# B's keys are transposed once, and GpSimd copies their high halves to the other 64 partitions

**Trace summary.** How to read it: one execution, slowest core, us unless ns; L and a number is a source line. 1 busy time by engine, 2 the same in 40 slices (tenths; PEclk the granted TensorE clock), 3 DMA queues, 4 the chain that set the end, 5 groups by cost and what they waited for, 6 DMA issues and landing times.

```text
span 188.7 us, 3730 instructions; the slowest of 8 cores (185.0 to 188.7 us)
## 1 busy us (share of the span) xinstructions
PE 180.1 (95%) x1180; PEld 122.8 (65%) x1180; DVE 93.9 (50%) x183; ACT 68.1 (36%) x151; POOL 27.9 (15%) x48
## 2 busy tenths in 40 slices
PE   6599999999999999999998999999999999999893
PEld 6478887756687678878575356346844588944561
DVE  0257874868676867485112898835444000123401
ACT  3276760276343246653106526343050214100000
POOL 5100000343523000050001781010000000010000
PEclk9969999999999999999999999999999999999999
DMA  4999999999369970799999699999999999999912
GB/s 95 234 340 321 349 326 339 337 325 340 130 212 280 304 321 0 215 266 274 361 339 346 222 293 280 308 360 347 328 339 333 342 332 347 342 335 333 350 41 56
DMA packets 8259, 53.51 MB, mean 284 GB/s; under 512 B 944, under 2 KB 1200, under 8 KB 2224
## 3 DMA queue, kind: packets, MB, share of 16 engines
q1 hardware_dynamic: 7792, 52.62, 85.6%
q10 hardware_dynamic: 448, 0.66, 1.1%
HBM read 53.01 MB, written 0.26 MB: 282 GB/s over the span
## 4 chain that ended last, share of the span: by engine, by line
PE 92%; DMA 4%; ACT 1%; issue 1%; DVE 0%; ACTq 0%; DVEq 0%
PE PS L1205 12%; PE PS L1156 10%; PE PS L1383 8%; PE PS L1209 6%; PE PS L1211 6%; PE PS L1210 6%; PE PS L1217 5%; PE PS L1278 5%; PE PS L1281 4%; PE PS L1284 4%; PE PS L1161 4%; PE PS L1172 4%; DMA xw_sb<-xw 4%; PE PS L1166 2%; PE PS L1188 2%; PE PS L1365 2%
## 5 line engine op out<-in xcount | busy, mean ns | idle before, releaser
L1205 PE MATMUL PS<-ring,ho 128*64 128x512 f32 x96 | 22.8, 601 | 0.0
L1156 PE MATMUL PS<-ring,ho 128*64 128x256 f32 x160 | 18.5, 382 | 0.0
L1156 PEld LDWEIGHTS PS<-ring,ho 128*64 128x64 f32 x160 | 11.0, 137 | 6.4 <-issue 1.5
L1383 PE MATMUL PS<-WT,home_h 128*128 128x256 f32 x64 | 14.5, 382 | 0.0
L732 ACT ACTIVATE Pr<-PS,st 128x512 f32<-128x512 f32 x12 | 8.2, 686 | 17.1 <-DVE st L1011 11.6
L547 POOL TENSOR_TENSOR st<-st,half_pow 128x4 f32<-128x4 f32 (+2 forms) x11 | 14.0, 1272 | 1.6
L1383 PEld LDWEIGHTS PS<-WT,home_h 128*128 128x128 f32 x64 | 11.9, 190 | 3.1 <-issue 1.6
L1209 PE MATMUL PS<-kv_hi,hT_hi 128*128 128x512 f32 x32 | 13.0, 406 | 0.0
L815 DVE TENSOR_TENSOR kv_lo<-ring,kv_hi 128x512 fp32r<-128x512 f32 x16 | 10.6, 686 | 4.4 <-ACT kv_hi L630 3.8
L1205 PEld LDWEIGHTS PS<-ring,ho 128*64 128x64 f32 x96 | 6.3, 136 | 10.0 <-issue 9.9
L1211 PE MATMUL PS<-kv_hi,hT_lo 128*128 128x512 f32 x32 | 12.7, 396 | 0.0
(11 more groups left out here) (254 smaller groups left out, 330.1 us busy)
## 6 DMA issues: line engine op xcount, KB each, us to landing
ring<-wst SPq DMA_DIRECT2D x40, 1024.0 KB, 13.2
home_h<-wst SPq DMA_DIRECT2D x3, 1024.0 KB, 16.3
ring<-xw SPq DMA_DIRECT2D x2, 1024.0 KB, 15.5
home_kv<-wst SPq DMA_DIRECT2D x2, 1024.0 KB, 18.9
xw_sb<-xw SPq DMA_DIRECT2D x3, 512.0 KB, 9.7
misc_sb<-misc SPq DMA_DIRECT2D x1, 800.0 KB, 19.1
xw_sb<-xw SPq DMA_DIRECT2D x1, 536.0 KB, 6.9
w_sb<-w SPq DMA_DIRECT2D x1, 256.0 KB, 19.2
```

The lines of the kernel that those rows point to most:

```text
L1156: ins = pe.matmul(bank[rows_(m), 0:HB], ho[:, k, HALO:QH], w[:, o:o + HB], start=k == 0, stop=k == NK - 1)
L1205: ins = pe.matmul(bank[rows_(n), :], ho[:, k, HALO:QH], w[:, o:o + BW], start=k == 0, stop=k == NK - 1)
L1383: ins = pe.matmul(PS[:, a, i * AH * Q:(i + 1) * AH * Q], x_, WT[:, t, :, :].rearrange("p h q -> p (h q)"), start=t == 0, stop=t == NT - 1)
```

**Starting point.**

| | before |
|---|---|
| time, median of 3 runs (lowest to highest) | 189.0 us (188.81 to 189.68) |
| the profiled execution's own time | 190.22 us |
| its span on the slowest core | 188.7 us |
| TensorE matmul busy | 180.1 us, 95% |
| VectorE / ScalarE / GpSimd busy | 93.9 / 68.1 / 27.9 us |
| chain that ended last, shares | TensorE 92%, DMA 4%, ScalarE 1%, issue 1% |
| from 74 to 120 us: TensorE busy, DMA share | 45.38 of 46 us, 0.90 |
| from 120 to 180 us: TensorE busy, DMA share | 59.09 of 60 us, 0.99 |

**Reference program.**

```python
qb = rms_norm(bq.reshape(Bn, S, B_GROUPS, B_HPG, B_DK), b_q_g[l]).transpose(0, 2, 3, 1, 4)
kv = bkv.reshape(Bn, S, N_NSA_BRANCH, 2, B_GROUPS, B_DK).transpose(2, 3, 0, 4, 1, 5)
k_slc = rms_norm(kv[1, 0], b_k_g[l, 1])          # 2 groups x 512 keys x 64
k_win = rms_norm(kv[2, 0], b_k_g[l, 2])          # the same shape
...
ss = jnp.einsum('bghqd,bgqnld->bghqnl', qb, kb).astype(jnp.float32) * scale
sw = jnp.einsum('bghqd,bgkd->bghqk', qb, kw).astype(jnp.float32) * scale
```

**Change tried.** For a tile, VectorE writes each normalised key once (256 columns and not 512), TensorE makes two transposes and not four, so that the two groups' keys come to lie on partitions 0 to 63 and 64 to 127. ScalarE copies them to partitions 0 to 63 of `K1` in two instructions, and VectorE makes `K2` in two. A new step `kdup` of GpSimd copies the tile of `K1` from partitions 0 to 63 to 64 to 127. It stands four times in GpSimd's list, between `ks sw 3` and `qs aq`. B's scores wait for all four.

```diff
 POOL_ORDER = """
-    cin, osum, sums, qs bq, ks sw 0, ks sw 1, xpad, ks sw 2, ks sw 3, qs aq, xb 1, ks ak 0, ks ak 1, ks ak 2, ks ak 3, phi2,
-    ptc, oas
+    cin, osum, sums, qs bq, ks sw 0, ks sw 1, xpad, ks sw 2, ks sw 3, kdup 0, kdup 1, kdup 2, kdup 3, qs aq, xb 1, ks ak 0, ks ak 1,
+    ks ak 2, ks ak 3, phi2, ptc, oas
 """
...
+        k_doubled = sem("k_doubled")
...
+        def tr_keys(g):
+
+            return tr_bank[g * DK:(g + 1) * DK, 0:HB].rearrange("p (b s) -> p b s", b=2)
+
+        def of_group(k, half, g, t):
+
+            return k[half * DK:(half + 1) * DK, g::2, t * P:(t + 1) * P]
...
+                elif kind == "kdup":
+                    wait_hi(pool, ("ktr", "sw", a))
+                    link(pool.tensor_copy(K1[DK:P, :, a * P:(a + 1) * P], K1[0:DK, :, a * P:(a + 1) * P].bitcast(F32)))
+                    pool.sem_inc(k_doubled, 1)
...
                         wait_tr_made(act, ("ktr",) + step[1:])
-                        act.activation(K1[:, :, t * P:(t + 1) * P], tr_bank.rearrange("p (b s) -> p b s", b=4), ACT.Copy).then_inc(tr_hi, 1)
+                        for g in range(G):
+                            ins = act.activation(of_group(K1, 0, g, t), tr_keys(g), ACT.Copy)
+                        ins.then_inc(tr_hi, 1)
...
-                        two = [P, 2 * G, 2, DK]
-                        ins = dve.tensor_tensor(kn[:, t * BW:(t + 1) * BW].rearrange("p (h m d) -> p h m d", m=2, d=DK),
-                                                v.unsqueeze(2).broadcast_to(two), kgain[:, 1:5, :].unsqueeze(2).broadcast_to(two), ALU.mult)
+                        ins = dve.tensor_tensor(kn[:, t * BW:t * BW + HB].rearrange("p (h d) -> p h d", d=DK), v, kgain[:, 1:5, :], ALU.mult)
...
                         wait_hi(dve, ("ktr",) + step[1:])
-                        src = tr_bank.rearrange("p (b s) -> p b s", b=4)
-                        free_tr(low(K2[0:DK, :, sl], src[0:DK], K1[0:DK, :, sl]))
+                        for g in range(G):
+                            ins = low(of_group(K2, 0, g, t), tr_keys(g), of_group(K1, 0, g, t))
+                        free_tr(ins)
...
-                        transposes(step, blocks(kn[:, t * BW:(t + 1) * BW], 4))
+                        transposes(step, blocks(kn[:, t * BW:t * BW + HB], 2))
...
                         wait_all_drained(pe, [("ktr", "sw", t) for t in range(NT)])
+                        pe.wait_ge(k_doubled, NT)
```

**Effect.** The kernel now needs 3.1% more time.

| | before | with the change |
|---|---|---|
| median time (lowest to highest) | 189.06 us (188.81 to 189.68, 4 executions) | 195.08 us (194.19 to 195.58, 4 executions) |
| ratio, 95% interval | 1 | 1.0311 (1.0286 to 1.0336) |
| the profiled execution's own time; span on its slowest core | 190.22; 188.7 us (core 4) | 194.76; 193.1 us (core 7) |
| TensorE matmul busy | 180.1 us | 181.8 us |
| GpSimd busy | 27.9 us | 30.1 us |

The change makes the kernel 6.0 us slower.

A forecast was written before the change was run, and what follows sets the result against it. TensorE was taken to bound the kernel around and behind the change. 189.0 us, plus 4.3 for the transpose bank freed later and 0.3 for the clock, gave 193.6 us, between 191.2 and 196.0 us.

The forecast's parts named there:

- the clock: TensorE's clock after the early wait: a drop could cost up to 1.6 us; a quarter of a microsecond counted, 0.3 summed.
- the hold-up: GpSimd's copies delay the power for A's queries, so VectorE's query-bank read and TensorE come late; 4.3 us in the sum.
- TensorE bounds the kernel and wins nothing back: Around and behind the change: TensorE is 92% of the last-ending chain; loss near 60 us can hardly be won back.
- Eight fewer transposes save about 1.1 us: Key tiles on TensorE: four transposes take about 0.60 us, so dropping eight saves about 1.1 us if nothing holds TensorE.
- a short hold-up: Rival: the delay before the projections stays short, leaving only the saved 1.1 us: 187.9 us; faster by over 0.5%, chance 0.05.
- When the projections start: TensorE's projections after the key transposes: begin at about 65.0 us and not at 61.13, 3.9 us late.
- When A's query transposes start: After the projections: VectorE frees the transpose bank for A's queries 4.3 us later than before.
- VectorE's late list: VectorE's work from query read to last key tile's low part shifts, ending about 70.6 us and not 66.03.
- the refill of the ring: Behind VectorE's splits: it shifts later with them, so no engine catches up; no size of its own given.

**Why the prediction was right.**

The forecast was 193.6 us, slower, against a measured 195.08 us. Direction and mechanism held, and the measured time is 1.5 us above the forecast. One term, the clock, was sized much too small: 0.3 us, for a measured 0.8. The rest of the miss is in the hold-up itself and the steps behind it: with the idle time filled, so that the clock stayed full, the kernel still took 5.0 us more than before (194.27 for 189.29), where the sum had 4.3.

**The main cause.** The four copies stood in GpSimd's in-order list ahead of the power that A's queries needed. VectorE could read the query bank only after it, and TensorE could write its next projections into that bank only after VectorE. TensorE stood idle for 4.35 us on core 5 and 4.44 us on the slowest core. With all of the change kept and only the copies moved behind the power, the wait was 0.21 us and the kernel took 189.85 us for 195.08. With the copies alone added to the old kernel, TensorE waited 4.18 us there and the kernel took 196.04 us.

**TensorE bounds the kernel and wins nothing back.** I said that time lost near 60 us is not regained. Right: the stretch from the first key tile's transposes to the first transposes of B's probabilities grew by 5.27 us on core 5 (22.40 to 27.67) and by 5.4 us in the mean of the eight cores, and the mean span of all cores and executions grew by 5.3 us (186.6 to 191.9).

**Eight fewer transposes save about 1.1 us.** Too much by about a quarter. Two transposes took 0.38 us, which is more than half of the 0.60 us of four. The stretch over three tiles went from 9.74 to 9.12 us, 0.21 us each, so about 0.8 us for four. It was no gain in the end either: with the copies out of the way the kernel was still 0.3% slower than before (interval 0.03% to 0.59%), because TensorE then waited 1.01 us at the next handover and the step behind it was 0.27 us longer, for 0.63 us saved ahead of them (core 5). So the 187.9 us that I gave for a short hold-up did not come either once the hold-up was short.

**When the projections start.** I put it at 3.9 us late. Counted from the first key transposes, they moved from 10.28 to 13.86 us on core 5, 3.6 us late. A copy took 0.61 us where nothing disturbed it, not my 1.0, and the power took 1.01 us, not 1.38. As I said, it was the wait for ScalarE's copy of the last tile that mattered: with three copies ahead of the power and the fourth behind it, the wait was 1.59 us and the time 191.35 us (a single execution).

**When A's query transposes start.** I let VectorE's late list set this, 4.3 us later. My own figures for VectorE (the bank free at 70.6 us and not at 66.03) make 4.6; 4.3 is right for the transposes, which before began 0.4 us after the bank came free. VectorE's part moved as forecast (its low part of the last tile ended 15.18 us after the first key transposes before, and 19.71 us after the change, 4.5 us later), but TensorE came later still, by 5.27 us, and did not wait for it: its own slow projections set the start. Only with the idle time filled did VectorE's list set it, 4.2 us later than before. The step behind the transposes was then 0.24 us longer than before (7.03 us for 6.79), which the sum did not have.

**The clock, the term that was off.** I counted 0.3 us for a possible drop of the clock and said it could cost 1.6. It fell on all eight cores, and in the total it cost 0.8 us (195.08 us, and 194.27 with the idle time filled; the intervals overlap). The 48 projection matmuls took 6.83 to 7.09 us on seven cores and 8.16 us on the slowest, for 5.40 before: 1.4 to 2.8 us. Not all of it was extra, since VectorE would have held TensorE for part of it: with 19 matmuls put into the idle time the projections took 5.40 us again, but the next step then waited 0.57 us. Over the whole stretch the filled kernel was 0.8 us shorter on core 5 and 2.0 us on core 7. The time is that of the slowest core, and that was core 7, with the longest slow stretch, in the profiled execution of the change. It need not be so: with the copies alone, core 3 (projections 8.06 us, span 195.1 us) was slower than core 7 (8.16 us, span 193.8 us). Reading this from one earlier clock dip of the profile and then counting a sixth of its 1.6 us was the mistake.

The page "TensorE: Matmul & The Clock Gate" of the Trainium skill (section "What's actually happening") says that the full clock is released by activity and that an idle TensorE falls back to half. The traces agree: the mean clock was 0.76 in the 7 us behind the idle time on core 5, 1.00 where the idle time was filled, and a gap of 1.59 us left the projections at 5.40 us.

**Transfers.** I said that the refill of the ring would shift and keep TensorE from catching up. The refill did shift (on core 5 the transfers stood still from about 66 to 72.5 us before, and from about 68.5 to 79.5 us after), but six of the eight cores have no wait of TensorE for a transfer, and two have one each, of 0.5 and 0.7 us near 134 us. Before, two cores had one as well (0.4 and 1.1 us). TensorE's own work is why it does not catch up.

**What to carry to other kernels.**

A step put on an engine with spare time costs its place in that engine's list, not its length: ask what the step waits for, and who waits for the next item behind it. Put work that depends on a late event behind the steps that do not and that another engine waits for. And when a saving lands on the engine that sets the time, look at the next handover too: unless the partner engine comes sooner as well, the saving can turn into a wait there, as it did here.

**What the runs showed of the hardware beyond what was expected.**

- **A wait of 4.4 us costs TensorE more than 4.4 us.** The matmuls behind it ran 1.4 to 2.8 us longer, by a different amount on each core; behind a wait of 1.58 to 1.67 us they ran at full clock on all eight. A part of the loss was hidden behind VectorE: filling the wait gave back 0.8 us in the kernel's time.
- **GpSimd's copies and VectorE's additions slow each other down.** With the change's four copies moved behind the power, a 64x512 copy took 1.06 us beside a VectorE addition of two SBUF tensors, and 0.61 us alone; VectorE's addition took 1.10 us for a usual 0.69. The row of that kernel (minimum, median and maximum in ns):

```profile
L830 DVE TENSOR_TENSOR kv_lo<-ring,kv_hi x16: 677/685/1097, 18.5 to 86.7; 128x512 fp32r<-128x512 f32 x16
```

  In the kernel with the change, the maximum of the same row is 694 ns. The page "SBUF — State Buffer" of the Trainium skill (section "SBUF: two separate sides") says that a VectorE operation with two SBUF inputs and a GpSimd operation that reads SBUF lock each other out in turn. The timeline agrees: the copy started 0.10 us after the first of two additions (0.69 us) and lasted 0.45 us longer than alone; the second addition started while the copy ran and took 0.41 us longer than usual.
- **Why the kernel with the copies behind the power was not faster than before** (189.85 us for 189.29) can be read from core 5, though it was not tested by a run of its own. There VectorE finished the last low part 6.26 us after the projections began (58.47 to 64.73), against 4.90 before (58.59 to 63.49). The 1.36 us are, but for rounding: 0.42 from the collision above, 0.18 from two pieces for one (0.86 for 0.68 us), 0.37 because VectorE's query read moved forward by less than TensorE's projections (it began 0.79 us before them, against 1.16), and 0.38 from a longer gap behind it (0.64 us for 0.26).
- **That last gap stays unexplained.** VectorE stands still between the query bank's steps and the next split for 0.62 to 0.66 us in every kernel with VectorE's new steps, and for 0.26 us in the kernel before and in the one with the copies alone. It was not followed further.
